# Three instead of two Strassen quads per feed-forward block, with the last piece of each one quad later

## What was changed

The positions with seven products become 1, 3 and 5 (with the quads 0, 1 and 2 of the contraction), except in block 9, where position 5 stays plain: 26 seven quads in the phase instead of 18. Piece 3 of a seven quad is taken after the two pieces of the quad behind it, on ScalarE, VectorE and TensorE alike (`order`); the `raw` slot of a seven quad is accordingly given back one quad later (`freed`). The sums of weight blocks are all made on VectorE by `block_sums`, in one go after piece 1 (as before; the function is only cut in two). `summed(f-1)` still stands behind piece 1 of position 1, which is now a seven quad's, and so behind `block_sums`; `gated_sum(f-1)` comes after piece 3 of position 1, which is behind position 2. The fold of block f moves behind the first piece of block f+1. The activation sums now cover six tiles instead of four: they are made in phase "ffn" after its sixth piece, from `Ax`, the sum of the high and low parts of x1, instead of in the phase before it. TensorE's wait before the first seven quad stands now before position 1.

```diff
...
-QUADS = [2, 3, 4, 0, 5, 1, 6, 7]
-SEVEN = {3: 0, 5: 1}
+QUADS = [3, 0, 4, 1, 5, 2, 6, 7]
+SEVEN = {1: 0, 3: 1, 5: 2}
+FSEV = len(SEVEN)
...
-SEVENS = ([PLAN["ffs"][0] + 8 * f + p for f in range(NSUM) for p in SEVEN]
+FFS = [PLAN["ffs"][0] + 8 * f + p for f in range(NSUM) for p in SEVEN if f < NSUM - 1 or p < 5]
+SEVENS = (FFS
           + [PLAN["down"][0] + c for c, k in enumerate(DOWN[0] + DOWN[1]) if k < DSEV])
 
 
 def sevens(g):
     return sum(x < g for x in SEVENS)
+
+
+def freed(g):
+
+    return halves(g + 1) + (2 if g in FFS else 0)
...
-    SH = at("SH", R0 + 40 * KB, [P, 4, 2, P], F32R)
-    Sf = at("Sf", R0 + 84 * KB, [P, 4, 2, P])
-    SL = at("SL", R0 + 84 * KB, [P, 4, 2, P], F32R)
+    SH = at("SH", R0 + 36 * KB, [P, 4, FSEV, P], F32R)
+    Sf = at("Sf", R0 + 80 * KB, [P, 4, FSEV, P])
+    SL = at("SL", R0 + 80 * KB, [P, 4, FSEV, P], F32R)
+    Ax = at("Ax", R0 + 30 * KB, [P, 2 * FSEV, T])
...
-                eng.wait_ge(lo_ready, halves(g - RAWS + 1))
+                eng.wait_ge(lo_ready, freed(g - RAWS))
...
-        eng.wait_ge(lo_ready, halves(PLAN["ffs"][0] + c - RAWS + 1))
+        eng.wait_ge(lo_ready, freed(PLAN["ffs"][0] + c - RAWS))
...
-        q = halves(PLAN[ph][0] + c) + n
+        g = PLAN[ph][0] + c
+        q = halves(g) + n + (2 if g in FFS and n == 3 else -1 if g - 1 in FFS else 0)
...
+    def order(f):
+
+        late = [p for p in SEVEN if 8 * (f - 1) + p + PLAN["ffs"][0] in FFS]
+        return [(pos, n) for p in range(8) for pos, n in
+                ([(p, n) for n in range(3 if p in late else 2)] + ([(p - 1, 3)] if p - 1 in late else []))]
+
+    def last_seven(f):
+        return max(p for p in SEVEN if 8 * (f - 1) + p + PLAN["ffs"][0] in FFS)
...
-            if h == 6:
-                act.wait_ge(x_parts, 4)
+            if h == 8:
+                act.wait_ge(x_parts, 5)
                 act.wait_ge(x1_st[0], 32)
+                act.wait_ge(x1_st[1], 32)
...
-            for pos in range(8):
-                c = 8 * (f - 1) + pos
-                for n in range(4 if pos in SEVEN else 2):
-                    if pos == 7 and n == 1:
-                        act.wait_ge(mm_done, piece("ffs", c - 2, 3)[0] + 1)
-                        act.wait_ge(acc_out[gate_blk(f - 1) % 2], gate_free(f - 1))
-                        act.activation(FO[:, 0, :], shared_banks(f)[0], ACT.Copy).then_inc(fold, 1)
-                    piece_hi(act, "ffs", c, n)
-                if pos == 2 and f > 1:
+            for pos, n in order(f):
+                if (pos, n) == (7, 0):
+                    act.wait_ge(mm_done, piece("ffs", 8 * (f - 1) + last_seven(f), 1)[0] + 1)
+                    act.wait_ge(acc_out[gate_blk(f - 1) % 2], gate_free(f - 1))
+                    act.wait_ge(acc_out[1 - gate_blk(f - 1) % 2], up_free(f - 1))
+                    act.activation(FO[:, 0, :], shared_banks(f)[0], ACT.Copy).then_inc(fold, 1)
+                piece_hi(act, "ffs", 8 * (f - 1) + pos, n)
+                if (pos, n) == (2, 1) and f > 1:
                     silu_summed(f - 1)
-                if pos == 6:
+                if (pos, n) == (6, 1):
                     gated_hi(f - 1)
...
-            if b == 0:
-                differences(dve, Sf, *(avT[:, j, k:4:2, :] for j in range(J) for k in range(2)), x_parts, 0)
...
+        def folded(f):
+            dve.wait_ge(mm_done, piece("ffs", 8 * (f - 1) + last_seven(f), 3)[0] + 1)
+            fold_shared(dve, FO, shared_banks(f), 5 * (f - 1))
...
-            if h == 7:
-                dve.wait_ge(x_parts, 5)
+            if h == 5:
+                dve.wait_ge(x1_st[0], 32)
+                dve.wait_ge(x1_st[1], 32)
+                tt(Ax[:, :, :], T1H[:, 0:2 * FSEV, :].bitcast(F32), T1L[:, 0:2 * FSEV, :].bitcast(F32), ADD).then_inc(x_parts, 1)
+                dve.wait_ge(x_parts, 1)
+                differences(dve, Sf, *(Ax[:, k::2, j * P:(j + 1) * P] for j in range(J) for k in range(2)), x_parts, 1)
+            if h == 8:
+                dve.wait_ge(x_parts, 6)
                 tt(SL[:, :, :, :], Sf[:, :, :, :], SH[:, :, :, :].bitcast(F32), SUB).then_inc(x_parts, 1)
             if h == 9:
                 dve.wait_ge(x1_st[0], 32)
                 dve.wait_ge(x1_st[1], 32)
...
         for f in range(1, NSUM + 1):
-            for pos in range(8):
+            for pos, n in order(f):
                 c = 8 * (f - 1) + pos
-                lower_parts(dve, "ffs", c)
-                if pos == 1:
+                piece_lo(dve, "ffs", c, n)
+                if n == 1 and is_seven("ffs", c):
+                    block_sums(dve, "ffs", c)
+                if (pos, n) == (0, 0) and f > 1:
+                    folded(f - 1)
+                if (pos, n) == (1, 1):
                     dve.wait_ge(mm_done, halves(PLAN["ffs"][0] + 8 * (f - 1)))
                     if f == 1:
                         gated(0)
                     else:
                         summed(f - 1)
-                if pos == 2 and f > 1:
+                if (pos, n) == (1, 3) and f > 1:
                     gated_sum(f - 1)
-                if pos == 6:
+                if (pos, n) == (6, 1):
                     gated_lo(f - 1)
-            fold_shared(dve, FO, shared_banks(f), 5 * (f - 1))
...
+            if h == 0:
+                folded(NSUM)
...
-        def seven_products(f, pos):
+        def seven_products(f, pos, n):
             r = SEVEN[pos]
-            if r == 0:
+            if r == 0 and n == 0:
                 pe.wait_ge(acc_out[gate_blk(f - 1) % 2], gate_free(f - 1))
                 pe.wait_ge(acc_out[1 - gate_blk(f - 1) % 2], up_free(f - 1))
-                pe.wait_ge(x_parts, 6)
-            seven_of("ffs", 8 * (f - 1) + pos, own_banks(f), shared_banks(f), T1H, T1L, SH, SL, QUADS[pos], r, r == 0, r == len(SEVEN) - 1)
+                pe.wait_ge(x_parts, 7)
+            seven_of("ffs", 8 * (f - 1) + pos, own_banks(f), shared_banks(f), T1H, T1L, SH, SL, QUADS[pos], r, r == 0, pos == last_seven(f), (n,))
...
         for f in range(1, NSUM + 1):
             if f > 1:
                 pe.wait_ge(fold, 5 * (f - 1))
-            for pos in range(8):
-                if pos in SEVEN:
-                    seven_products(f, pos)
+            for pos, n in order(f):
+                if is_seven("ffs", 8 * (f - 1) + pos):
+                    seven_products(f, pos, n)
                 else:
-                    eight_products(f, pos)
+                    eight_products(f, pos, n)
...
```

More of the change, by code:

```diff
@@ L424, in piece_hi @@
         if n >= 2:
-            eng.wait_ge(b_sum, 3 * sevens(PLAN[ph][0] + c) + (1 if n == 2 else 3))
+            eng.wait_ge(b_sum, sums_before(PLAN[ph][0] + c) + (1 if n == 2 else 3))
         eng.wait_ge(mm_done, q - (SPLITS - 1))
@@ L432, in piece_lo, with sums_before, two_sums, block_sums @@
         eng.tensor_tensor(wlo[:, s, 0:m, :], raw[:, c % RAWS, tiles, :], whi[:, s, 0:m, :].bitcast(F32), ALU.subtract).then_inc(lo_ready, 1)
-    def block_sums(eng, ph, c):
-        n, w = 3 * sevens(PLAN[ph][0] + c), raw[:, c % RAWS, :, :]
+    def sums_before(g):
+        return 3 * sevens(g)
+    def order(f):
[4 more added lines that the diff above has]
+        return max(p for p in SEVEN if 8 * (f - 1) + p + PLAN["ffs"][0] in FFS)
+    def two_sums(eng, ph, c):
+        w = raw[:, c % RAWS, :, :]
         eng.wait_ge(lo_ready, piece(ph, c, 1)[0] + 1)
         eng.tensor_tensor(w[:, 0:2, :], w[:, 0:2, :], w[:, 1:4:2, :], ALU.add).then_inc(b_sum, 1)
+    def block_sums(eng, ph, c):
+        n, w = sums_before(PLAN[ph][0] + c), raw[:, c % RAWS, :, :]
+        two_sums(eng, ph, c)
         eng.wait_ge(b_sum, n + 1)
@@ L1320, in _ @@
             if c == 4:
-                act.wait_ge(x_parts, 11)
+                act.wait_ge(x_parts, 12)
                 act.activation(SHd[:, :, :, :], Sfd[:, :, :, :], ACT.Copy).then_inc(x_parts, 1)
@@ L1969, in _ @@
                 tt(Af[:, :, :], T2bH[:, 0:2 * DSEV, :].bitcast(F32), T2bL[:, 0:2 * DSEV, :].bitcast(F32), ADD).then_inc(x_parts, 1)
-                dve.wait_ge(x_parts, 7)
-                differences(dve, Sfd, *(Af[:, k::2, j * P:(j + 1) * P] for j in range(J) for k in range(2)), x_parts, 7)
+                dve.wait_ge(x_parts, 8)
+                differences(dve, Sfd, *(Af[:, k::2, j * P:(j + 1) * P] for j in range(J) for k in range(2)), x_parts, 8)
             if c == 5:
-                dve.wait_ge(x_parts, 12)
+                dve.wait_ge(x_parts, 13)
                 tt(SLd[:, :, :, :], Sfd[:, :, :, :], SHd[:, :, :, :].bitcast(F32), SUB).then_inc(x_parts, 1)
@@ L2615, in x_of, with eight_products @@
             return (slice(None), k, slice(j * P, (j + 1) * P))
[L2617 to L2620, removed]
-                pe.wait_ge(lo_ready, q + 1)
-                for t in range(HALF):
-                    for j in range(J):
-                        m = three(own_banks(f)[n][j], T1H, T1L, x_of(2 * QUADS[pos] + t, j), s, t, pos == 0 and t == 0, pos == 7 and t == 1)
-                m.then_inc(mm_done, 1)
```

(13 more changed lines are left out.)

## The program it belongs to

```python
def reference(x, w_in, w_out, ...):
    x = first_block(x, w_in, w_out, ...)
    return second_block(x, ...)          # attention, then retention; untouched by the change

def first_block(x, ...):                 # x: [1, 256, 2048], all float32
    ...                                  # mixers and output projection: x is now "x1"
    h = rms_norm(x, norm_ffn[l])
    x = x + (jax.nn.silu(h @ w_ffn_gate[l]) * (h @ w_ffn_up[l])) @ w_ffn_down[l]
    return x                             # gate and up: [2048, 5632], down: [5632, 2048]
```

## Where the time went without the edit

| what | value |
|---|---|
| three timed runs | 2166.32, 2166.47, 2166.47 us (median 2166.47) |
| profiled execution, its own time | 2167.23 us |
| its span, first to last instruction | 2165.5 us |
| mean granted TensorE clock | 0.999 |
| busy TensorE, VectorE, ScalarE | 99%, 70%, 50% of the span |
| phase "ffs" (blocks f = 1 to 9) in the trace | about 424.6 to 804.1 us |

### Its profile

One profiled execution on the slowest core, in us unless ns is written; L12 is line 12 of the kernel. 1 busy time (PEld: TensorE's weight loads), 2 busy tenths in 40 slices (PEclk: granted clock), 3 DMA queues, 4 the chain that ended last, 5 costly groups with the idle time before them and its releaser, 6 DMA issues.

```text
span 2165.5 us, 26086 instructions
## 1 busy us (share of the span) xinstructions
PE 2151.5 (99%) x9865; PEld 1784.5 (82%) x9865; DVE 1513.4 (70%) x1873; ACT 1083.4 (50%) x1355; POOL 219.1 (10%) x376
## 2 busy tenths in 40 slices
PE   9999999999999999999999999999999999999998
PEld 7878888888888888888888888888888888888886
DVE  6676676688888886858566876687766666666546
ACT  6554664455555554535444455445544444444333
POOL 1013024000000001000011361010000000000000
PEclk9999999999999999999999999999999999999999
DMA  9558468667767767667676786766666656765763
GB/s 318 198 176 223 151 227 269 205 189 219 231 187 212 234 213 223 200 221 230 212 230 195 198 229 177 274 225 204 185 205 207 196 187 191 213 186 201 253 202 110
DMA packets 380843, 455.12 MB, mean 210 GB/s; under 512 B 168193, under 2 KB 203409, under 8 KB 379584
## 3 DMA queue, kind: packets, MB, share of 16 engines
q1 hardware_dynamic: 364016, 414.98, 61.4%
q0 software_dynamic: 16432, 38.44, 5.8%
q10 hardware_dynamic: 288, 0.27, 0.0%
HBM read 415.33 MB, written 8.39 MB: 196 GB/s over the span
## 4 chain that ended last, share of the span: by engine, by line
PE 97%; DVE 1%; ACT 1%; DMA 0%; issue 0%; SPq 0%; POOL 0%; ACTq 0%
PE bank L537 21%; PE bank L539 21%; PE bank L538 21%; PE bank L2610 8%; PE bank L2611 8%; PE bank L2612 8%; PE bank L551 1%; PE bank L553 1%; PE bank L552 1%; PE bank L2745 1%; PE bank L2732 1%; PE bank L2442 0%; PE bank L570 0%; DMA mT<-mS 0%; PE bank L2841 0%; PE bank L2842 0%
## 5 line engine op out<-in xcount | busy, mean ns | idle before, releaser
L516 DVE TENSOR_TENSOR wlo<-raw,whi 128x1024 fp32r<-128x1024 f32 (+1 forms) x537 | 643.4, 1213 | 391.4 <-ACT whi L509 389.9
L509 ACT ACTIVATE whi<-raw 128x1024 fp32r<-128x1024 f32 (+1 forms) x537 | 555.7, 1051 | 446.2 <-PE bank L539 418.1
L537 PE MATMUL bank<-whi,T1H 128*128 128x512 f32 (+1 forms) x1524 | 597.3, 392 | 0.0
L539 PE MATMUL bank<-whi,T1L 128*128 128x512 f32 (+1 forms) x1524 | 590.5, 387 | 0.0
L538 PE MATMUL bank<-wlo,T1H 128*128 128x512 f32 (+1 forms) x1524 | 590.1, 387 | 0.0
L427 ACT ACTIVATE whi<-raw 128x1024 fp32r<-128x1024 f32 (+1 forms) x264 | 265.0, 1016 | 268.9 <-PE bank L2612 215.0
L432 DVE TENSOR_TENSOR wlo<-raw,whi 128x1024 fp32r<-128x1024 f32 (+1 forms) x264 | 301.4, 1167 | 96.4 <-ACT whi L427 93.1
L537 PEld LDWEIGHTS bank<-whi,T1H 128*128 128x128 f32 x1524 | 286.3, 188 | 59.3 <-issue 2.3
L539 PEld LDWEIGHTS bank<-whi,T1L 128*128 128x128 f32 x1524 | 286.0, 188 | 59.0
L538 PEld LDWEIGHTS bank<-wlo,T1H 128*128 128x128 f32 x1524 | 286.3, 188 | 56.8
L2610 PE MATMUL bank<-whi,T1H 128*128 128x512 f32 x486 | 189.1, 389 | 0.0
(11 more groups left out here) (471 smaller groups left out, 2603.9 us busy)
## 6 DMA issues: line engine op xcount, KB each, us to landing
raw<-in_ret_w_in SPq DMA_DIRECT2D x64, 1024.0 KB, 5.5
raw<-in_w_ffn_down SPq DMA_DIRECT2D x44, 1024.0 KB, 5.7
raw<-in_attn_w_in SPq DMA_DIRECT2D x40, 1024.0 KB, 5.6
raw<-in_w_in SPq DMA_DIRECT2D x39, 1024.0 KB, 5.4
raw<-in_w_ffn_gate SPq DMA_DIRECT2D x72, 512.0 KB, 3.9
raw<-in_w_ffn_up SPq DMA_DIRECT2D x72, 512.0 KB, 4.9
raw<-in_ret_w_in SPq DMA_DIRECT2D x64, 512.0 KB, 4.7
raw<-in_ret_w_out SPq DMA_DIRECT2D x32, 1024.0 KB, 5.1
```

The source lines that it names most:

```text
L509: eng.activation(hi_[:, s, :, :n], raw[:, c % RAWS, HALF * hf:HALF * (hf + 1), :n], ACT.Copy).then_inc(hi_ready, 1)
L516: eng.tensor_tensor(lo[:, s, :, :n], raw[:, c % RAWS, HALF * hf:HALF * (hf + 1), :n], hi_[:, s, :, :n].bitcast(F32), ALU.subtract).then_in ...
L537: eng.matmul(o, TH[:, kt, xs], hi_[:, s, t, :n], start=first and t == 0, stop=False)
L539: m = eng.matmul(o, TL[:, kt, xs], hi_[:, s, t, :n], start=False, stop=last and t == HALF - 1)
```

## A guess before measuring

TensorE, busy throughout a block, was taken to bound the kernel, with VectorE's order deciding waits. -5.44 + 8 x (1.38 + 2.31) + 0.3 = +24.4 us gave a median of 2190.9 us, range 2179 to 2203.

## Timing with the edit

The edit cost 1.3% of the run time.

| | before | after |
|---|---|---|
| median of the runs | 2166.46 us (4 runs, 2166.32 to 2166.47) | 2195.09 us (4 runs, 2194.72 to 2197.19) |
| profiled execution, its own time | 2167.23 us | 2195.46 us |
| its span | 2165.5 us | 2193.7 us |
| mean granted TensorE clock | 0.999 | 0.996 |

The ratio is 1.0134, with an interval of 1.0121 to 1.0146. The change makes the kernel slower by 28.6 us, where 24.4 were forecast.

What follows compares the result with a forecast made beforehand.

Steps and rivals of the forecast that it cites:

- Removed work: Feed-forward blocks: 26 seven quads for 18, three matmuls each, take 5.44 us off TensorE.
- First wait: Start of position 1, blocks 2 to 9: TensorE waits for `summed`, behind the block sums; 1.38 us a block.
- Second wait: Position 3, piece 2, blocks 2 to 9: its low part comes late behind `gated_sum` and sums; 2.31 us a block.
- Block 1: Position 1 of block 1, where `gated(0)` stands in place of `summed`: 0.3 us once.
- Phase "ffn": Activation sums made there delay the seventh piece's low part: just met, 0 taken, up to 1.1 us.
- No third wait: Rest of the block: position 5, piece 2 is handed over in time, with only 0.7 us spare; no cost.
- SyncE's queue nothing: Loads for position 7 and the next position 1, and the block's transposes, land in time; no cost.
- The sum: Whole kernel: all terms together make it 24.4 us slower.
- No wait is left: Rival, VectorE from position 1 to 3: it works far enough ahead, only 5.44 us remain, 2161.0 us; chance 0.06.
- One wait falls away: Rival, positions 1 and 3: without the second wait 2172.4 us, without the first 2179.5 us; chance 0.09.
- A third wait, for weights: Rival, next block's start: loads for positions 1 and 2 share bandwidth and land late; 18 us more, 2209; chance 0.08.

Runs made afterwards that it cites:

- e1: Changed kernel, but in position 1 VectorE empties the old block's banks (`summed`) before the three block sums; 2178.91 us, ratio 1.0056 to the kernel before.
- e4: Changed kernel with only two seven quads per block, at positions 1 and 5, in all nine blocks; 2179.25 us.
- e5: Changed kernel with only two seven quads per block, at positions 1 and 3, in all nine blocks; 2205.32 us.
- e11: Changed kernel with `gated_sum` run on 32 of 512 columns at the same place, so work is left out; 2174.3 us.
- e2: Changed kernel with `gated_sum` moved behind the first piece of position 4, and its transposing DMAs and `gated_hi`/`gated_lo` later; 2209.84 us.
- e9: e2 with the swap of e1; 2189.91 us, ratio 1.0105 to the kernel before.
- e7: e6 plus `gated_sum` split (multiplications in position 3, transposes in position 4), transfers as in e2; 2191.64 us, ratio 1.0119 to the kernel before.
- e13: Changed kernel with banks emptied first, some sums later, `gated_sum` split and later, `gated_lo` on GpSimd, transposing DMAs shared between SyncE and GpSimd; 2169.58 us, ratio 1.0013.
- e6: Changed kernel with the second and third block sum of each seven quad made on GpSimd, VectorE keeping the first; 2187.91 us.

## Afterwards

### Why the prediction was right

**Removed work** (-5.44): right, 24 matmuls less.

**First wait** (1.38 a block): right. It measures 1.40; `summed` starts 4.19 in, the step's very number. e1 removes it by moving `summed`, e4 shows it alone.

**Second wait** (2.31 a block): right in mechanism, too large by 0.24. It measures 2.07. `gated_sum` starts 12.82 in, not 12.98: low 1.3 came at 11.68, not 11.75, and `gated_sum` 1.14 behind it, not 1.23. That is 0.16; most of the rest is low 3.0 and 3.1 together, 1.82 and not 1.87 (755.33 to 757.15). e5 has it without more work, e11 without `gated_sum` has not. Over eight blocks the term is 1.9 us too high.

**Block 1** (0.3): undersized by 0.5. I had counted only 1.0; 1.2 waits too. **Phase "ffn"** (0): 0.12, of a bound of 1.1; `Ax` took 1.75 and a difference 0.55 to 0.56, as estimated. **No third wait, SyncE's queue nothing**: right here. But there was little to spare on that queue: with twelve DMAs in front of the next block's loads in e2 and e9, where the kernel after has eight, those loads were late.

**The sum** (+24.4) lacked one term, the granted clock. The prediction let the 1.00 of the earlier trace rows stand for a block with waits in it, though TensorE had not been idle in that block at all; three falls of 1.64 us are 4.9. This is the one term that was missing, and its cause stays open (see the last section). 4.9 for the clock, 0.5 for block 1, 0.1 for phase "ffn" and 0.2 for the first wait, less 1.9 for the second, make 3.8 of the 3.9 us by which the profiled execution stands above 2191.6. Part of the closeness is luck: the second wait was 1.9 us too high and the clock 4.9 us too low, and these have opposite signs.

**The rivals.** "No wait is left" was wrong: both chains bind, and the rule of the Trainium skill that the prediction named (Perfetto Trace Analysis, Identifying the Most-Contended Engine), to work first on the busiest engine, did not forecast this change: TensorE is the busiest in both pages, and taking 5.44 us of work off it made the kernel slower. "One wait falls away" is what e1 (no first wait) and e11 (no second) made on purpose: 2178.9 and 2174.3, where the rival had 2179.5 and 2172.4. "A third wait, for weights" did not come here, but the same queue made it in e2, e7 and e9.

### What to carry to other kernels

A busy share says whether work fits on average, not whether it fits where it is put. Before moving work onto an engine that runs in order, write down its program order between the last thing it must wait for and the next thing the bound engine waits for. Output that frees the bound engine's banks goes first, work that only prepares goes behind it (16 us for one swap here). And when a step moves later, look at what stands behind its transfers on the same queue.

### What the runs showed of the hardware that was not expected

**The clock can fall after one short idle.** In the feed-forward's blocks 2 to 9 it fell only behind idle times of 1.78 us or more: after 3 of 8 (1.79 to 1.81 us) in after, 6 of 8 in e5 (1.78 to 1.81), 7 of 8 in e2 (1.91 to 2.28), not after one of 1.95 in e9, once after the 2.96 in e13. It never fell behind one of 1.67 or less (after's 1.16, e1's 1.43, e6's 1.67). Each fall has some seven or eight matmuls 0.43 us apart, at the 1.2 GHz level, and costs about 1.6 us (after). Why some idles of 1.8 us are followed by it and others not stays open.

**GpSimd and VectorE** nearly double each other's time when both read only SBUF (float32): 1.29 to 2.16 and 1.22 to 2.31 us (e6). Beside a VectorE instruction that reads one input from PSUM, GpSimd's addition kept its 1.30 us.
